# First attention of a two-block network rewritten: a head's products among the weight tiles, its mask in PSUM, an earlier split of its output, and the banded query turn through PSUM

## The edit

- A head's order of tiles is key, key, query, query, value, value, gate, gate, in two accumulators that alternate. Keys and queries are turned apart, the keys while the query tiles run.
- The scores' mask is no longer added by one-row matmuls. The masked places of PSUM are set once to the negative constant, and no score matmul writes there; the key columns now begin with the meta tokens.
- The turn of a head's weights runs between the high and the low pieces of its last gate tile. The sum of squares runs after the second piece of the next head's first tile.
- After the last head three quarters of the output are split while that head's normalization still runs, and a product's first tile (`opening`) multiplies 12 of 16 row tiles with both halves before it waits for the last quarter. `opening` serves the other products with splits of four as well.
- The 8 heads are written out instead of a hardware loop.
- In the banded attention the query turn reads its first factor from PSUM and keeps its product and its sine table there.

```diff
+        def opening(pe, phase_name, acc, rh, rl, n, split):
+
+            q = FIRST[phase_name]
+            pe.wait_ge(hi_done, q + 1)
+            for kts in (range(12), range(12, KT)):
+                for kt in kts:
+                    if kt % split.size == 0:
+                        pe.wait_ge(split.V.sem, split.V.at(f"l{kt // split.size}"))
+                    nc.tensor.matmul(acc[:, 0:n], wh[:, q % 2, kt, :], rh[:, kt, 0:n], start=(kt == 0), stop=False)
+                    nc.tensor.matmul(acc[:, 0:n], wh[:, q % 2, kt, :], rl[:, kt, 0:n], start=False, stop=False)
+                for kt in kts:
+                    if kt % 8 == 0:
+                        pe.wait_ge(lo_done, 2 * q + kt // 8 + 1)
+                    ins = nc.tensor.matmul(acc[:, 0:n], wl[:, q % 2, kt, :], rh[:, kt, 0:n], start=False,
+                                           stop=(kt == 15))
+            return ins
...
+                        if first(i, t, self.split) and self.split.size == 4:
+                            opening(eng, self.units, ps[:, 0, :], *self.rhs, self.n, self.split).then_inc(tile_done, 1)
+                            continue
...
+        def attn_a_sum(pe, i):
+            A, T = SA["a"], SA["t"]
+            pe.wait_ge(A.sem, A.at("sqo", i))
+            for d in range(2):
+                ins = mm(ps[:, 2, 0:NT], c("ones"), fa["sqo"][:, d, :], start=(d == 0), stop=(d == 1))
+            ins.then_inc(T.sem, T.step("osum"))
+
         def attn_a_pe(pe):
+
+
             A, T, V = SA["a"], SA["t"], SA["v"]
-            qk, v, p0, p1, pm = fa["qk"], fa["v"], fa["p0"], fa["p1"], fa["pm"]
-
-            def body(i):
-
-                for t in range(6):
-
-                    if t == 0:
-                        if ran(i - 1):
-                            pe.wait_ge(V.sem, V.at("vm", i - 1))
-                    elif t == 1:
-                        if ran(i - 1):
-                            pe.wait_ge(A.sem, A.at("v1", i - 1))
-                    elif t < 4:
-                        if ran(i - 1):
-                            pe.wait_ge(A.sem, A.at(f"g{t - 2}", i - 1))
+            k, q, v, p0, p1, pm = fa["k"], fa["q"], fa["v"], fa["p0"], fa["p1"], fa["pm"]
+            freed = ("g0", "g1", "k0", "k1", "q0", "q1", "v0", "v1")
+            lower, upper = slice(0, 64), slice(64, 128)
+
+            for i in range(HEADS_A):
+                for t in range(7):
+                    acc = ps[:, t % 2, :]
+                    if t >= 2 or i:
+                        pe.wait_ge(A.sem, A.at(freed[t], i if t >= 2 else i - 1))
+                    if t or not i:
+                        if t == 6:
+                            attn_a_scores(pe, i, lower, upper)
+                        tile(pe, "a", 8 * i + t, 0, 0, [(acc, hh, hl, ALL)], NT,
+                             ready=first(i, t, split_a)).then_inc(tile_done, 1)
                     else:
-                        pe.wait_ge(A.sem, A.at(f"qk{t - 4}", i))
-                    tile(pe, "a", t, i, 8, [(ps[:, t % 4, :], hh, hl, ALL)], NT,
-                         ready=first(i, t, split_a)).then_inc(tile_done, 1)
-
-                pe.wait_ge(V.sem, V.at("radd", i))
-                if ran(i - 1):
-                    pe.wait_ge(A.sem, A.at("wT", i - 1))
-                if ran(i - 1):
-                    pe.wait_ge(V.sem, V.at("var", i - 1))
-                if ran(i - 1):
-                    pe.wait_ge(V.sem, V.at("o1", i - 1))
-                for a in range(2):
-                    k = qk[:, 2 + a, :]
-                    q = qk[:, a, :]
-                    o = ps[:, 4, 144 * a:144 * a + 144]
-                    mm(o[:, 128:144], q[:, 0:128], k[:, 256:NT])
-                    mm(o[:, 0:128], q[:, 0:128], k[:, 0:128], stop=False)
-                    mm(o[:, 64:128], c("low", 1), c("neg", 1), start=False)
-                    o = ps[:, 5 + a, :]
-                    mm(o[:, 0:NT], q[:, 128:256], k, stop=False)
-                    mm(o[:, 192:256], c("low", 1), c("neg", 1), start=False)
-                    ins = mm(ps[0:META, 4, 288 + META * a:288 + META * (a + 1)], q[:, 256:NT], k[:, 256:NT])
-                ins\
-                    .then_inc(T.sem, T.step("scores"))
-
+                        for piece in range(6):
+                            if piece == 2:
+                                attn_a_sum(pe, i - 1)
+                            ins = part(pe, "a", 8 * i, piece, acc, hh, hl, NT)
+                        ins.then_inc(tile_done, 1)
                 pe.wait_ge(A.sem, A.at("v1", i))
...
+                for piece in range(4):
+                    part(pe, "a", 8 * i + 7, piece, ps[:, 1, :], hh, hl, NT)
 
                 pe.wait_ge(V.sem, V.at("wm", i))
-                pe.wait_ge(A.sem, A.at("e5", i))
-                nc.tensor.transpose(ps[:, 4, 0:128], p0[:, 0, 0:128], c("ident"))
-                nc.tensor.transpose(ps[:, 4, 128:256], p1[:, 0, 0:128], c("ident"))
-                nc.tensor.transpose(ps[:, 4, 256:384], p1[:, 0, 128:256], c("ident"))
-                nc.tensor.transpose(ps[0:META, 5, 0:128], p0[:, 0, 128:144], c("ident"))
-                nc.tensor.transpose(ps[0:META, 5, 128:256], p1[:, 0, 256:NT], c("ident"))
-                nc.tensor.transpose(ps[0:META, 5, 256:NT], pm[0:META, 0, :], c("ident", META)[:, 0:META])\
+                nc.tensor.transpose(ps[:, 2, 0:128], p0[:, 0, META:144], c("ident"))
+                nc.tensor.transpose(ps[:, 2, 128:256], p1[:, 0, META:144], c("ident"))
+                nc.tensor.transpose(ps[:, 2, 256:384], p1[:, 0, 144:NT], c("ident"))
+                nc.tensor.transpose(ps[0:META, 3, 0:128], p0[:, 0, 0:META], c("ident"))
+                nc.tensor.transpose(ps[0:META, 3, 128:256], p1[:, 0, 0:META], c("ident"))
+                nc.tensor.transpose(ps[0:META, 3, 256:NT], pm[0:META, 0, :], c("ident", META)[:, 0:META])\
                     .then_inc(T.sem, T.step("wt"))
+                for piece in (4, 5):
+                    ins = part(pe, "a", 8 * i + 7, piece, ps[:, 1, :], hh, hl, NT)
+                ins.then_inc(tile_done, 1)
 
                 pe.wait_ge(A.sem, A.at("wT", i))
                 pe.wait_ge(V.sem, V.at("wTm", i))
@@ -527,102 +528,150 @@
                     ins = mm(o[:, 128:256], v[:, 1, f], fa["wT"][:, 256:384], start=False)
                 ins\
                     .then_inc(T.sem, T.step("pv"))
-                pe.wait_ge(A.sem, A.at("sqo", i))
+            attn_a_sum(pe, HEADS_A - 1)
...
+        def attn_a_scores(pe, i, lower, upper):
+            A, T, V = SA["a"], SA["t"], SA["v"]
+            k, q = fa["k"], fa["q"]
+            pe.wait_ge(V.sem, V.at("qadd", i))
+            for a in range(2):
+                o = ps[:, 4 + a, :]
+
+                def scores(rows, query, keys, at):
+                    return nc.tensor.matmul(o[rows, at + keys.start:at + keys.stop], q[:, a, query], k[:, a, keys],
+                                            start=True, stop=True, skip_group_check=True)
+                scores(slice(0, 128), slice(0, 128), slice(0, 80), 0)
+                scores(slice(0, 128), slice(128, 256), slice(0, 208), BLOCK1)
+                scores(upper, upper, slice(80, 144), 0)
+                scores(upper, slice(192, 256), slice(208, NT), BLOCK1)
+                ins = scores(slice(0, META), slice(256, NT), slice(0, META), META_Q)
+            ins\
+                .then_inc(T.sem, T.step("scores"))
+
+            pe.wait_ge(A.sem, A.at("v1", i))
+            if i:
+                pe.wait_ge(V.sem, V.at("var", i - 1))
+            for tok in range(2):
                 for d in range(2):
-                    ins = mm(ps[:, 5, 0:NT], c("ones"), fa["sqo"][:, d, :], start=(d == 0), stop=(d == 1))
-                ins\
-                    .then_inc(T.sem, T.step("osum"))
-            repeat(pe, HEADS_A, body)
+                    nc.tensor.transpose(ps[:, 2, 256 * tok + 128 * d:256 * tok + 128 * d + 128],
+                                        fa["vT"][:, d, 128 * tok:128 * tok + 128], c("ident"))
+            for d in range(2):
+                ins = nc.tensor.transpose(ps[0:META, 3, 128 * d:128 * d + 128], fa["vT"][:, d, 256:NT], c("ident"))
+            ins\
+                .then_inc(T.sem, T.step("vt"))
...
+                act.wait_ge(tile_done, done("a", 8 * i + 6))
+                if i:
+                    act.wait_ge(V.sem, V.at("og1", i - 1))
+                nc.scalar.activation(fa["ga"][:, 0, :], ps[:, 0, 0:NT], ACT.Silu)\
+                    .then_inc(A.sem, A.step("g0"))
+                round_weights(act, "a", 8 * i + 8)
                 act.wait_ge(T.sem, T.at("wt", i))
-                nc.scalar.activation(fa["wT"], ps[:, 4, 0:384], ACT.Copy)\
+                nc.scalar.activation(fa["wT"], ps[:, 2, 0:384], ACT.Copy)\
                     .then_inc(A.sem, A.step("wT"))
+                act.wait_ge(tile_done, done("a", 8 * i + 7))
+                nc.scalar.activation(fa["ga"][:, 1, :], ps[:, 1, 0:NT], ACT.Silu)\
```

(128 more changed lines are left out.)

45 lines of the change are left out of this document (14 added, 31 removed).

## The computation

```python
def diff_attn_layer(x, ...):
    h = rms_norm(x, norm_g)
    q, k, v, gate = jnp.split(h @ w_in, 4, axis=-1)
    q, k = partial_rope(q), partial_rope(k)      # of 128 columns, 32 are turned
    for s in range(0, L, 128):                   # query blocks
        sc = q[s:e] @ k[:kend].T * scale         # masked by chunks of 64 tokens
        p = softmax(where(chunk(key) <= chunk(query), sc, -inf))
        w = p[:, :, 0] - lam * p[:, :, 1]
        o = w @ v[:kend]
    o = rms_norm(o, subln_g) * (1.0 - lambda_init)
    return x + (o * silu(gate)) @ w_out
```

## Where the time went without the edit

| what | value |
|---|---|
| time, median of 3 runs | 2917.0 us (2915.68 to 2917.77) |
| the profiled execution: its own time | 2955.29 us |
| the profiled execution: its span | 2953.4 us |
| PE busy | 2759.6 us (93%) |
| POOL busy (`wl`) | 1898.9 us (64%) |
| ACT busy | 1170.1 us (40%) |
| DVE busy | 987.1 us (33%) |
| chain that ended last | PE 35%, issue 35%, POOL 27%, DVE 2% |
| granted TensorE clock, mean | 0.945 |
| idle of the `wh` with `hh` matmuls, ended by a split's `hl` | 42.0 us in the whole program |

### One profiled run, no edit

How to read it: one execution, slowest core, us unless ns; L and a number is a source line. 1 busy time by engine, 2 the same in 40 slices (tenths; PEclk the granted TensorE clock), 3 DMA queues, 4 the chain that set the end, 5 groups by cost and what they waited for, 6 DMA issues and landing times.

```text
span 2953.4 us, 58160 instructions
## 1 busy us (share of the span) xinstructions
PE 2759.6 (93%) x23974; PEld 2646.0 (90%) x23974; DVE 987.1 (33%) x1306; ACT 1170.1 (40%) x1302; POOL 1898.9 (64%) x786
## 2 busy tenths in 40 slices
PE   6999999898899897998999999999979999999996
PEld 6889988898888896998989898999969999999996
DVE  3222222305565403012545546334043022130232
ACT  3333333334455533544343434243334343343432
POOL 3655565575555583855656555578838888888784
PEclk8888898899999998988999999999989999999998
DMA  4444344343444363544434444446626666666563
GB/s 166 124 130 123 114 132 123 114 149 111 126 122 131 112 185 114 174 140 120 129 110 134 119 122 122 123 143 192 194 86 186 186 186 186 184 185 188 172 187 114
DMA packets 120001, 425.29 MB, mean 144 GB/s; under 512 B 12672, under 2 KB 18944, under 8 KB 119552
## 3 DMA queue, kind: packets, MB, share of 16 engines
q1 hardware_dynamic: 115104, 416.53, 47.6%
q10 hardware_dynamic: 4704, 5.77, 0.6%
HBM read 418.05 MB, written 4.19 MB: 143 GB/s over the span
## 4 chain that ended last, share of the span: by engine, by line
PE 35%; issue 35%; POOL 27%; DVE 2%; POOLq 0%; ACT 0%; DMA 0%; DVEq 0%; ACTq 0%; SPq 0%
POOL wl L2084 27%; PE ps L223 10%; PE ps L214 10%; PE ps L216 10%; PE ps L251 3%; PE ps L1404 1%; DVE og L355 1%; PE ps L1833 1%; PE ps L1840 1%; PE ps L1835 1%; DVE xT L347 0%; POOLq L2087 0%; DVE hl L1868 0%; DVE arena L341 0%; DMA raw<-weights 0%
## 5 line engine op out<-in xcount | busy, mean ns | idle before, releaser
L2084 POOL TENSOR_TENSOR wl<-raw,wh 128x1024 fp32r<-128x1024 f32 x782 | 1898.7, 2449 | 1020.3 <-ACT wh L195 1020.0
L195 ACT ACTIVATE wh<-raw 128x2048 fp32r<-128x2048 f32 x391 | 747.8, 1912 | 753.8 <-PE ps L223 456.2
L214 PE MATMUL ps<-hh,wh 128*128 128x256 f32 (+1 forms) x3568 | 920.6, 294 | 51.7 <-DVE hl L283 42.0
L216 PE MATMUL ps<-hl,wh 128*128 128x256 f32 (+1 forms) x3568 | 912.0, 292 | 0.0
L214 PEld LDWEIGHTS ps<-hh,wh 128*128 128x128 f32 x3568 | 701.6, 197 | 59.5 <-issue 42.4
L216 PEld LDWEIGHTS ps<-hl,wh 128*128 128x128 f32 x3568 | 703.1, 197 | 0.8
L223 PE MATMUL ps<-hh,wl 128*128 128x256 f32 (+1 forms) x3568 | 469.3, 284 | 0.0
L223 PEld LDWEIGHTS ps<-hh,wl 128*128 128x128 f32 x3568 | 448.6, 189 | 0.3 <-POOL wl L2084 0.3
L214 PE MATMUL ps<-gh,wh 128*128 128x256 f32 x1280 | 307.5, 282 | 1.8 <-DVE gl L1952 1.8
L216 PE MATMUL ps<-gl,wh 128*128 128x256 f32 x1280 | 305.0, 280 | 0.0
L214 PEld LDWEIGHTS ps<-gh,wh 128*128 128x128 f32 x1280 | 242.3, 189 | 7.6 <-issue 5.4
(11 more groups left out here) (287 smaller groups left out, 2724.0 us busy)
## 6 DMA issues: line engine op xcount, KB each, us to landing
raw<-weights SPq DMA_DIRECT2D x782, 512.0 KB, 3.6
xT<-tokens SPq DMA_DIRECT2D x1, 2176.0 KB, 8.9
spill<-xT ACTq DMA_DIRECT2D x1, 2048.0 KB, 7.5
xT<-spill ACTq DMA_DIRECT2D x1, 2048.0 KB, 10.0
out<-xT SPq DMA_DIRECT2D x1, 2048.0 KB, 7.5
C<-consts SPq DMA_DIRECT2D x1, 1984.0 KB, 11.9
arena<-lora ACTq DMA_DIRECT2D x4, 384.0 KB, 3.1
P<-params SPq DMA_DIRECT2D x1, 125.0 KB, 13.0
```

The source lines that it names most:

```text
L195: nc.scalar.activation(wh[:, m % 2, :, :].rearrange("p a b -> p (a b)"), raw[:, 2 * (m % 2):2 * (m % 2) + 2, :, :].rearrange("p a b c -> p ...
L214: nc.tensor.matmul(acc[0:m, 0:n], wh[:, slot, kt, 0:m], rh[:, kt, 0:n], start=(kt == kts[0]), stop=False)
L216: nc.tensor.matmul(acc[0:m, 0:n], wh[:, slot, kt, 0:m], rl[:, kt, 0:n], start=False, stop=False)
L2084: nc.gpsimd.tensor_tensor(wl[:, s // 2, h, :], raw[:, s, :, :], wh[:, s // 2, h, :].bitcast(F32), ALU.subtract)\
```

## Measured

Run time went down by 3.5%.

The changed kernel takes 2829.32 us (median of 4, 2825.39 to 2833.28) where the kernel before takes 2916.34 us (median of 4, 2913.83 to 2917.77): a ratio of 0.9647, 95% interval 0.9591 to 0.9702, or 87.0 us less. The profiled execution took 2830.08 us, so here the trace and the timed executions agree. The one of before did not: 2955.29 us against a median of 2917.

A forecast was written before the change was run, and what follows sets the result against it. TensorE was taken to bound the first attention; some 85 us from eight heads, about 6 from the early split and 3 from opening and query turn led to 2825 us, range 2797 to 2860.

The forecast's parts named there:

- three of its terms: Whole kernel: some 85 us from eight heads, about 6 from the early split, 3 from opening and query turn.
- The first attention bounds through TensorE, and its excess goes: First attention: TensorE bounds it; eight tiles take 48 us, and a head falls from 68.2 to about 57.6 us.
- a loss of some 2.5 us a head: First attention: clock loss expected to stay in each head, by likeness to the banded attention's mean clock of 0.96.
- 7 plus 2.5 forecast: First attention, a head's own products: scores and value turn 2.8, weight turn 0.7, value product 2.4, sum 0.9; plus clock loss.
- 85 us from the eight heads: First attention: a head takes about 57.6 instead of 68.2 us, so eight heads give some 85 us back.
- cutting long stretches of sparse float32 work: First attention: the change cuts these stretches; the clock had fallen to half in both groups of a head's products.
- 6 us from the early split: Output split: the early split fills about 6 of the 42.0 us of idle that splits cause.
- 3 us from opening tile and query turn together: Products' first tile (opening) and banded attention's query turn: together they may add 3 us of gain.
- that VectorE had room: VectorE, ScalarE and GpSimd should not become the limit; GpSimd needs 39 us in a head of 57.
- The other side: Accumulators and longer ScalarE order make every tile wait over 1.4 us, all 94 us lost, 2925 us; slower chance 0.03.

## Review

### Why the total was right and three of its terms were not

The forecast was 2825 us (2797 to 2860), and the kernel takes 2829.3 us. The total holds by luck: of its three terms two were too large and one was far too small, and the errors nearly cancel.

**The main cause.** Of 88.6 us between an execution of before with 2916.9 us of span and one after with 2828.3 us, 57.5 us come from the first attention, 29.8 us from the banded attention, and 1.3 us from all the rest. In the first attention TensorE had waited in every head, run one-row mask products, and lost its clock in most heads; in the banded one VectorE's query turn waited for GpSimd and TensorE for VectorE.

**The first attention bounds through TensorE, and its excess goes: right.** The prediction set eight tiles at 48 us and put the rest of a head down to its own products, waits and half clock. After the change TensorE is busy for 444.00 of 444.00 us and a head takes 56.20 us. The clock is at 1.00 throughout, where a loss of some 2.5 us a head was expected to stay. What stays above the tiles is about 8 us, against 7 plus 2.5 forecast. One part of the 7 was too small: the product with the values was put at half of its 4.86 us at half clock, 2.4 us, and takes 3.07 at full clock.

**85 us from the eight heads: too large a term.** It was reckoned from the execution profiled first, with 68.2 us a head, although that execution took 2955.29 us where the timed ones had a median of 2917, and the text took its durations as they stood. In ten more executions of the unchanged kernel, those of 2911 to 2920 us have a mean clock of 0.958 to 0.961, and those of 2941 to 2950 us have 0.946 to 0.951. In a profiled one of the faster group the seven intervals between heads are 64.0 us on average, with some falls missing; so the first attention had 57.5 us to give, not 87.4 as against the first trace.

**Where a head's time went, piece by piece.** A head of before without any fall takes 60.9 us. With the copy of the turned weights moved ahead of a weight rounding on ScalarE, it takes 59.4: 1.5 us of waiting. With the mask matmuls left out too, 57.6: 1.8 us of work. The product order among the tiles gives the last 1.4 us: the changed kernel with the old order put back alone takes 57.6 and not 56.2. That is 4.7 us a head; the rest, 3.1 us in the faster group and 7.3 in the execution profiled first, is the clock.

**What kept the clock: partly not as forecast.** The prediction held that cutting long stretches of sparse float32 work would do it. The old serial order put back alone kept the clock at 1.00, and so did the mask matmuls put back alone. Over 46 to 490 us the kernel before has a mean clock of 0.89 in the execution profiled first and 0.94 in the one of the faster group. Moving the copy alone gives 0.98, leaving out the masks alone 0.94, both together 0.99 with one fall left. So most of the falls came from the 2.09 us wait, with the mask work adding some, and not from the order of the products as such. Why the same code falls in one head and not in the next stays open; no run varied when a head begins.

The Trainium skill, "TensorE: Matmul & The Clock Gate", section "What's actually happening", says that "the default state is throttled, and activity releases the throttle"; the traces agree as far as that goes, with 0.50 granted from 149.2 to 156.0 us of the first trace of before and 1.00 again once the tiles have run. With the old serial order put back in the changed kernel, waits of 0.61 and 0.71 us in every head left the clock at 1.00.

**6 us from the early split: too large a term.** Of the 42.0 us of idle that the prediction counted as caused by splits, 39.9 us are left after the change (35.2 in plain tiles and 4.7 in `opening`). At the first attention's output 5.88 us of idle became 0.80, 3.43 and 0.44. What the early quarters win there is nearly lost again, since VectorE works on the last head while GpSimd subtracts: its third quarter takes 3.03 us and the others 1.29. With the split and the plain first tile put back, the changed kernel took 2837.5 us, 8.2 us more; but the wait is then 9.39 us, longer than the 5.88 of before, so that number is no measure of what the split gave. Only 4.2 of the 8.2 us lie at this product; the source of the rest was not traced.

**3 us from opening tile and query turn together: the query turn was mis-sized.** With the banded query turn put back on SBUF alone the kernel took 2854.3 us, 24.9 us more. The failed step is this term itself, for which the prediction gave no row: that VectorE had room was argued from a head of the first attention, and nothing was read of what TensorE waits for in the banded one. The sine product and the sum took 2.40 and 2.47 us in seven of 16 steps, where GpSimd worked, and 0.42 us otherwise. The copy that feeds the next product stood behind them, so in one such step TensorE waited 2.31 us and then ran 3.4 us at half clock.

The Trainium skill, "SBUF — State Buffer", section "SBUF: two separate sides", calls the port pair of VectorE and GpSimd an exclusive lock, taken by a VectorE operation with two SBUF inputs against a GpSimd operation that reads SBUF, and held for the whole instruction. The traces agree: each of the two ends 0.28 us after a GpSimd subtraction of about 2.45 us, and with one input in PSUM neither does.

**The other side, a wait of every tile for its accumulator, did not come.** With two accumulators TensorE has no idle time in 444 us. The time given for that side was also summed wrongly: 64 tiles of 1.4 us are 90 us, and giving back all of a gain of 94 us ends near the 2917 us of before, not at 2925.

### What to carry to other kernels

Before a sum is made from a trace, its time is compared with the timed executions: of the 38 us too many here, 30 lay in one stage, with falls of the clock that a faster execution does not have. In this kernel, whose TensorE is busy 93% of the time, a wait of 2 us in every head cost twice, once as time and once as clock, and moving one copy ahead of one rounding gave most of the clock back. Where GpSimd streams all the time, it pays to look at each elementwise VectorE operation with both inputs in SBUF that TensorE waits for; here one input in PSUM took the wait away. And what it costs to undo a part in the changed kernel need not be what the part gave over the kernel before.

### What the runs showed of the hardware that was not expected

- The times of the unchanged kernel on one core gather in two groups 30 us apart, with a few between, and the granted clock tells them apart: 0.958 to 0.961 against 0.946 to 0.951. Four executions with the copy moved lie closer together: 2896.66 to 2900.26 us.
- A VectorE operation of 128x4 numbers is held as well, and it has a single tensor input. After the change this scaling in the banded attention takes 2.32 us in 15 of 16 steps (mean 2.19), and each of these ends 0.02 to 0.03 us after a GpSimd subtraction; before the change it took 2.32 us in every other step. The operation behind it takes 0.15 us:

```profile
766.38 2.32 DVE L959 TENSOR_SCALAR arena<-arena 128x4 f32<-128x4 f32 x1
768.62 0.15 DVE L961 TENSOR_TENSOR arena<-P,arena 128x4 f32<-128x4 f32 x1
```
